# A second query chunk and part of the output projection between the steps of a cross-attention

### Which function is being tuned?

```python
def memory_cross_attention(h, m, w_q, w_kv, w_o):      # S=512 tokens, M=256 memory rows, D=1024
    q = (h @ w_q).reshape(B, S, 4, 256)
    kv = (m @ w_kv).reshape(B, M, 2, 4, 256)
    logits = jnp.einsum('bshd,bmhd->bhsm', q, kv[:, :, 0]) * 256 ** -0.5
    p = jax.nn.softmax(logits, axis=-1)
    o = jnp.einsum('bhsm,bmhd->bshd', p, kv[:, :, 1]).reshape(B, S, D)
    return o @ w_o

    ...
    x = x + memory_cross_attention(hx, m, w_xq[l], w_xkv[l], w_xo[l])
    hf = rms_norm(x, norm_ffn_g[l])
    x = x + moe_ffn(hf, ...)        # logits = hf @ w_router + b_router; top 4 of 32 experts
```

### What was edited?

Only the first query chunk is computed ahead of the steps. The second one (96 matmuls) is issued in portions of 16 behind steps 0 to 5; then the first column chunk of the output projection (96 matmuls) in portions of 4 behind steps 9 to 11 and 13 to 15, 12 behind the last value product, the rest after it. Up to step 8 all logits use bank 4 and all transposes bank 5; later odd steps use banks 1 and 3. The splits of the four `xo` units stand behind steps 2, 4, 8 and 10 on ScalarE and VectorE. The bias preparation on VectorE is moved ahead of the steps, with its buffers elsewhere. The second column chunk of the projection runs by token tile, with the router's transposes and logits of earlier tiles inside, and the splits of the first four expert units are spread in another way.

```diff
-LOGITS = (0, 0, 1, 2)
+LOGITS = (0, 2, 4, 6)
+XO_PREPS = (2, 4, 8, 10)
+CROSS_FILLS = tuple(16 * min(it + 1, 6) + 4 * min(max(it - 8, 0), 3) + 4 * min(max(it - 12, 0), 3)
+                    + 12 * min(max(it - 16, 0), 1) for it in range(18))
+CROSS_LOGITS = tuple(1 if st > 8 and st % 2 else 4 for st in range(XH * TT))
+XO_FIRST = ([(k, t) for k in range(6) for t in (0, 1)] + [(k, t) for t in (2, 3) for k in range(6)]
+            + [(k, t) for k in (6, 7) for t in range(TT)])
+CROSS_TURNS = tuple(3 if st > 8 and st % 2 else 5 for st in range(XH * TT))
...
 # ScalarE
-            for ch in OF["xq"]:
-                read_chunk(ch, lambda i, b: s.activation(qxT[:, 4 * ch.c + i, :], b, ACT.Copy, scale=MEM ** -0.5),
-                           held_back=2 * ch.c)
+            read_chunk(OF["xq"][0], lambda i, b: s.activation(qxT[:, i, :], b, ACT.Copy, scale=MEM ** -0.5),
+                       held_back=RING)
...
+            act.wait_ge(bias3_ready, 1)
             for it in range(XH * TT + 1):
...
+                if it == 6:
+                    act.wait_ge(unit_used, OF["xq"][1].end_unit)
+                    read_second_q(0).then_inc(tile_emptied, 1)
+                    read_second_q(1).then_inc(tile_emptied, 1)
+                if it == 7:
+                    read_second_q(2)
+                    read_second_q(3).then_inc(act_emptied, 1)
-                if st % TT == TT - 1 and st >= TT:
+                if st % TT == 2 and st > TT:
                     cross_out(st // TT - 1)
+                if it in XO_PREPS:
+                    prep_to(xo_unit + XO_PREPS.index(it) + 1)
...
+            prep_to(DENSE_UNITS + 2)
             square_ffn(0)
...
+            turned_x(2)
+            prep_to(DENSE_UNITS + 3)
             square_ffn(3)
             store_residual(3)
-            turned_x(2)
             turned_x(3, 1)
+            prep_to(DENSE_UNITS + RING)
             store_hf(3)
...
 # VectorE
-            prep_to(OF["xq"][-1].end_unit + RING - 2)
+            prep_to(OF["xq"][-1].end_unit)
+            # the bias preparation, unchanged, from behind the steps
             for it in range(XH * TT + 1):
...
-                if st % TT == TT - 1 and st >= TT:
+                if st % TT == 2 and st > TT:
                     cross_out(st // TT - 1)
+                if it in XO_PREPS:
+                    prep_to(xo_unit + XO_PREPS.index(it) + 1)
...
+            prep_to(DENSE_UNITS + 2)
+            for t in range(3):
+                dve.wait_ge(xo_tiled, t + 1)
+                add_x(t)
+                scale_hf(t)
+            router_logits(0)
+            router_logits(1)
             dve.wait_ge(unit_used, OF["xo"][-1].end_unit)
             add_x(3)
-            prep_to(DENSE_UNITS + 3)
...
 # TensorE
-            for ch in OF["xq"]:
-                dense(ch, hxThi, hxTlo, True, (turn_lo, (KT + KT // 2, 2 * KT)))
-            pe.wait_ge(act_emptied, OF["xq"][-1].emptied)
+            dense(OF["xq"][0], hxThi, hxTlo, True, (turn_lo, (KT + KT // 2, 2 * KT)))
+            pe.wait_ge(act_emptied, OF["xq"][0].emptied)
+            def cross_fill():     # yields after each matmul: xq chunk 1, then the parts XO_FIRST of xo chunk 0
...
             def cross_logits(st):
                 h, qt = st // TT, st % TT
-                if st >= 2:
-                    pe.wait_ge(xexp, st - 1)
+                if st >= 1 and st != 9:
+                    pe.wait_ge(xexp, st if st < 9 else st - 1)
+                if st == 2 * TT:
+                    pe.wait_ge(tile_emptied, 4 * len(FILL) + 2)
+                if st == 9:
+                    pe.wait_ge(act_emptied, OF["xq"][1].emptied)
...
+                cross_fill_to(CROSS_FILLS[it])      # the end of each step
+            cross_fill_to(CHUNK_MMS + 3 * len(XO_FIRST))
...
+            pe.wait_ge(xpT_ready, XH * TT)
+            pe.wait_ge(xo_lo, 2 * XH)
+            xo_second(0, range(KT))
+            xo_second(1, range(KT))
+            turn_tile(0)
+            xo_second(2, range(KT))
+            pe.wait_ge(wr_scaled, 1)
+            turn_tile(1)
+            tile_logits(0)
+            xo_second(3, range(KT // 2))
             turn_tile(2)
-            tile_logits(0)
             tile_logits(1)
+            xo_second(3, range(KT // 2, KT))
+            tile_logits(2)
             turn_tile(3)
-            tile_logits(2)
             tile_logits(3)
```

More of the change, by code:

```diff
@@ L234, in build @@
         junk_x = at("junk_x", 200, [P, D])
-        qxT = at("qxT", 176, [P, KT, T])
+        qxT = at("qxT", 144, [P, KT, T])
         pT = at("pT", 192, [P, 2, 2, T])
         ex = at("ex", 200, [P, 4, MEM])
-        braw = at("braw", 144, [96, 3 * D])
+        braw = at("braw", 182, [96, 3 * D])
         bias3 = at("bias3", 176, [96, 3 * D], BF16)
-        btmp = at("btmp", 184, [96, 3 * D], BF16)
+        btmp = at("btmp", 194, [96, 3 * D], BF16)
         junk_ffn = at("junk_ffn", 192, [P, D])
@@ L410, in build @@
         out_mean, out_rstd = sem("out_mean"), sem("out_rstd")
-        out_first, xo_first, xo_third = sem("out_first"), sem("xo_first"), sem("xo_third")
+        out_first, xo_tiled = sem("out_first"), sem("xo_tiled")
         first_sel_ready, first_ps, first_ready = sem("first_sel_ready"), sem("first_ps"), sem("first_ready")
@@ L622, in _ @@
             pool.dma_start(X[:, :, :], A["x"][0].rearrange("(t p) d -> p t d", p=P)).then_inc(x_again, 16)
-            pool.wait_ge(turned, 3 * KT)
             for n in range(3):
@@ L1026, in _, with read_second_q @@
             prep_to(OF["out"][-1].end_unit + RING)
-            for ch in OF["xq"]:
-                read_chunk(ch, lambda i, b: s.activation(qxT[:, 4 * ch.c + i, :], b, ACT.Copy, scale=MEM ** -0.5),
-                           held_back=2 * ch.c)
+            read_chunk(OF["xq"][0], lambda i, b: s.activation(qxT[:, i, :], b, ACT.Copy, scale=MEM ** -0.5),
+                       held_back=RING)
+            def read_second_q(i):
+                return s.activation(qxT[:, 4 + i, :], ps[:, OF["xq"][1].bank + i, :], ACT.Copy, scale=MEM ** -0.5)
             def cross_out(h):
@@ L1034, in cross_out @@
                     act.wait_ge(xo_ps, 2 * h + j + 1)
-                    s.activation(oThi[:, 2 * h + j, :], ps[:, 4 + j, :], ACT.Copy).then_inc(xo_hi, 1)
+                    s.activation(oThi[:, 2 * h + j, :], ps[:, 6 + j, :], ACT.Copy).then_inc(xo_hi, 1)
+            xo_unit = OF["xo"][0].first_unit
+            act.wait_ge(bias3_ready, 1)
             for it in range(XH * TT + 1):
@@ L1040, in _ @@
                     act.wait_ge(xneg, it + 1)
-                    s.activation(ex[:, it % 4, :], ps[:, it % 2, 0:MEM], ACT.Exp, bias=xst[:, it % 4, 0:1],
+                    s.activation(ex[:, it % 4, :], ps[:, CROSS_LOGITS[it], 0:MEM], ACT.Exp, bias=xst[:, it % 4, 0:1],
                                  accum_out=xst[:, it % 4, 1:2]).then_inc(xexp, 1)
@@ L1049, in _ @@
                         act.wait_ge(xo_ps, 2 * (h - 1))
-                    s.activation(pT[:, h % 2, :, qt * P:(qt + 1) * P], ps[:, 2 + st % 2, 0:MEM].rearrange(
+                    s.activation(pT[:, h % 2, :, qt * P:(qt + 1) * P], ps[:, CROSS_TURNS[st], 0:MEM].rearrange(
                         "p (k q) -> p k q", k=2), ACT.Copy).then_inc(xpT_ready, 1)
-                if st % TT == TT - 1 and st >= TT:
+                if it == 6:
[6 more added lines that the diff above has]
+                if st % TT == 2 and st > TT:
                     cross_out(st // TT - 1)
+                if it in XO_PREPS:
+                    prep_to(xo_unit + XO_PREPS.index(it) + 1)
             cross_out(XH - 1)
-            prep_to(OF["xq"][-1].end_unit + RING)
-            act.wait_ge(bias3_ready, 1)
             def square_ffn(t):
@@ L1079, in turned_x @@
                 s.activation(xT[:, t % 2, 0:4 * banks, :].rearrange("p k n -> p (k n)"),
-                             ps[:, 4 + 2 * (t % 2):4 + 2 * (t % 2) + banks, :].rearrange("p b n -> p (b n)"), ACT.Copy
-                             ).then_inc(xT_ready, 1)
+                             ps[:, 2 * t:2 * t + banks, :].rearrange("p b n -> p (b n)"), ACT.Copy).then_inc(xT_ready, 1)
+            prep_to(DENSE_UNITS + 2)
             square_ffn(0)
+            store_residual(0)
+            store_hf(0)
+            turned_x(0)
             square_ffn(1)
-            store_hf(0)
+            store_residual(1)
             store_hf(1)
-            store_residual(0)
-            store_residual(1)
-            turned_x(0)
             turned_x(1)
             square_ffn(2)
-            prep_to(DENSE_UNITS + 1)
+            store_residual(2)
             store_hf(2)
-            store_residual(2)
-            prep_to(DENSE_UNITS + RING)
+            turned_x(2)
+            prep_to(DENSE_UNITS + 3)
             square_ffn(3)
             store_residual(3)
-            turned_x(2)
             turned_x(3, 1)
+            prep_to(DENSE_UNITS + RING)
             store_hf(3)
@@ L1477, in _ @@
```

(157 more changed lines are left out.)

### What does the profiler show before the change?

One profiled execution on the slowest core, in us unless ns is written; L12 is line 12 of the kernel. 1 busy time (PEld: TensorE's weight loads), 2 busy tenths in 40 slices (PEclk: granted clock), 3 DMA queues, 4 the chain that ended last, 5 costly groups with the idle time before them and its releaser, 6 DMA issues.

```text
span 1760.9 us, 22457 instructions
## 1 busy us (share of the span) xinstructions
PE 1655.7 (94%) x7739; PEld 1302.7 (74%) x7739; DVE 1342.4 (76%) x1184; ACT 1123.2 (64%) x1030; POOL 652.0 (37%) x480
## 2 busy tenths in 40 slices
PE   7999999999989898999999999999999999999993
PEld 5877767889866576877777777777777777777772
DVE  5444563426343569999999999999999999999992
ACT  4135565234323245777887887888878888888882
POOL 5002221000000025436455455456456456456542
PEclk9999999999999998999999999999999999999996
DMA  9321121424441138999999999999999999999993
GB/s 319 103 92 65 61 82 60 151 78 146 161 122 48 60 128 286 392 387 398 396 399 402 399 400 400 402 402 399 401 400 399 403 395 400 403 398 394 400 368 105
DMA packets 93730, 493.11 MB, mean 280 GB/s; under 512 B 10461, under 2 KB 10530, under 8 KB 44426
## 3 DMA queue, kind: packets, MB, share of 16 engines
q1 hardware_dynamic: 82368, 459.30, 65.8%
q0 software_dynamic: 9824, 28.05, 6.1%
q10 hardware_dynamic: 1482, 5.01, 0.7%
HBM read 476.44 MB, written 20.38 MB: 282 GB/s over the span
## 4 chain that ended last, share of the span: by engine, by line
PE 45%; DVE 26%; issue 15%; ACT 6%; DMA 5%; POOL 0%; DVEq 0%; SPq 0%; ACTq 0%; POOLq 0%
DVE wlo L1549 18%; PE ps L1826 7%; PE ps L1828 7%; PE ps L1827 7%; PE ps L2225 5%; ACT whi L1114 4%; DMA raw<-in_w_down 4%; PE ps L2303 3%; PE ps L2279 2%; DVE glu L1589 2%; PE ps L1949 2%; PE ps L1951 2%; PE ps L1953 2%; DVE lin L1591 1%; PE ps L1976 1%
## 5 line engine op out<-in xcount | busy, mean ns | idle before, releaser
L1549 DVE TENSOR_TENSOR wlo<-raw,whi 128x2048 fp32r<-128x2048 f32 x380 | 847.2, 2284 | 31.1 <-ACT whi L1114 30.4
L1114 ACT ACTIVATE whi<-raw 128x2048 fp32r<-128x2048 f32 x380 | 716.0, 1913 | 96.1 <-DMA raw<-in_w_gu 56.2
L700 POOL TENSOR_TENSOR mark<-ident 1x1 f32<-1x1 f32 x32 | 158.2, 4945 | 344.6 <-ACT ybuf L1156 223.4
L1275 DVE TENSOR_TENSOR wlo<-raw,whi 128x2048 fp32r<-128x2048 f32 x52 | 119.4, 2319 | 147.4 <-ACT whi L846 147.4
L701 POOL DMA_INDIRECT moe_rows<-ybuf,ycur x32 | 205.2, 6413 | 6.7 <-issue 6.7
L2279 PE MATMUL ps<-whi,xhi 128*128 128x512 f32 x544 | 151.7, 401 | 11.1 <-DVE xlo L1554 11.1
L2279 PE MATMUL ps<-wlo,xhi 128*128 128x512 f32 x544 | 146.6, 391 | 0.0
L2279 PE MATMUL ps<-whi,xlo 128*128 128x512 f32 x544 | 146.5, 391 | 0.0
L846 ACT ACTIVATE whi<-raw 128x2048 fp32r<-128x2048 f32 x52 | 98.1, 1917 | 72.2 <-DVE branch L1426 30.2
L2225 PE MATMUL ps<-whi,xhl 128*128 128x512 f32 x480 | 132.3, 397 | 9.7 <-DVE xhl L1559 9.4
L2279 PEld LDWEIGHTS ps<-whi,xhi 128*128 128x128 f32 x544 | 100.8, 190 | 38.8 <-issue 17.4
(11 more groups left out here) (383 smaller groups left out, 3060.3 us busy)
## 6 DMA issues: line engine op xcount, KB each, us to landing
raw<-in_w_gu SPq DMA_DIRECT2D x256, 1024.0 KB, 9.8
raw<-in_w_down SPq DMA_DIRECT2D x128, 1024.0 KB, 8.3
raw<-in_w_in SPq DMA_DIRECT2D x14, 1024.0 KB, 9.9
raw<-in_w_gate SPq DMA_DIRECT2D x8, 1024.0 KB, 5.0
raw<-in_w_xkv SPq DMA_DIRECT2D x8, 1024.0 KB, 5.0
raw<-in_w_attn_up SPq DMA_DIRECT2D x4, 1024.0 KB, 4.9
raw<-in_w_out SPq DMA_DIRECT2D x4, 1024.0 KB, 5.6
raw<-in_w_xq SPq DMA_DIRECT2D x4, 1024.0 KB, 6.8
```

The source lines that it names most:

```text
L700: g.tensor_tensor(mark[:, 0:1], ident[0:1, 0:1], ident[0:1, 1:2], ALU.add)
L1114: s.activation(his[m % DEPTH], raws[m % RAWS], ACT.Copy).then_inc(hi_done, 1)
L1275: v_.tensor_tensor(wlo[:, u % RING, :], raw[:, u % RING, :], whi[:, u % RING, :].bitcast(F32), ALU.subtract).then_inc(lo_done, 1)
L1549: v_.tensor_tensor(los[m % DEPTH], raws[m % RAWS], his[m % DEPTH].bitcast(F32), ALU.subtract).then_inc(lo_done, 1)
```

### What were the times without the change?

| | before |
|---|---|
| median time of three runs | 1763.04 us (1760.1 to 1766.2) |
| span of the profiled execution; its own time is among the runs above | 1760.9 us |
| PE busy | 1655.7 us, 94% |
| DVE busy | 1342.4 us, 76% |
| ACT busy | 1123.2 us, 64% |
| DMA, mean over the span | 280 GB/s |
| chain that ended last | PE 45%, DVE 26%, issue 15%, ACT 6%, DMA 5% |

### Did it help?

Slower: a run takes 1.2% more time than it did.

The changed kernel takes 1785.24 us (1784.49 to 1785.52, four runs) beside 1763.42 us of the kernel before: a ratio of 1.0118, 95% interval 1.0102 to 1.0134, slower by 21.8 us. The profiled execution's span is 1783.4 us beside 1760.9.

The account below looks back on a forecast made before the run. TensorE was taken to set the pace of the 123 us stage: about 109 us of work, gaps growing from 14 to about 26 us, so routing about 11 us later, plus about 1.5 for one more split: 1774 us, range 1760 to 1781.

Parts of the forecast that it names:

- That no work is removed and that nearly all of the delay reaches the end: Whole changed stage: the change moves no work away; expert loads wait for the first gather, so nearly all delay reaches the end.
- That the splits in series open gaps because the next maximum waits behind them: Between attention steps: four weight splits, 1.86 us on ScalarE then 2.25 on VectorE, in series, hold up the next maximum.
- The sizes forecast for the four gaps: TensorE at steps 2 and 4: about 2.3 us of gap each; at steps 8 and 10: about 5 and 4 us.
- The sum of gaps, 26 us in place of 14: TensorE, second query chunk to last router logit: gaps total about 26 us in place of 14, routing ends about 11 later.
- the first step: Start of the attention steps: the serial first step adds 1.3 us of TensorE gap.
- the halves of head outputs: In the attention steps: the halves of head outputs add about 4 us of TensorE gap.
- reading the second query chunk: Behind steps 6 and 7: reading the second query chunk there costs about 4 us of gap.
- query evacuation and the last router turn: In the changed stage: query evacuation and the last router turn together add 3 us of gap.
- That 132 matmuls go into the gaps at 0.226 us each, and a value product takes 3.44: TensorE in the stage: 96 + 36 matmuls fill gaps at 0.226 us each; four value products take 3.44 us each.
- One split more behind the router, about 1.5 us: Behind the router: one more split keeps VectorE busy beside the first gather, costing about 1.5 us.
- That the time could end on the other side because the splits slip under fill matmuls: Between steps: splits hidden, clock full, gaps 8 us, time about 1757 us; chance of faster by over 0.3%: 0.16.

### Why was the prediction too low?

The forecast was 1774 us, 11 more than before, with 1781 as the upper end; the change cost 21.8. The main cause of the measured outcome: four splits of weight units, ScalarE's half and VectorE's half in series (1.9 + 2.3 us), stand between the attention's steps, open gaps of 1.86, 1.87, 3.69 and 3.61 us on TensorE, and TensorE runs at its lower clock for a while behind them. With the splits done on GpSimd and all else as changed, the kernel took 1770.2 us: 15.1 of the 21.8 us gone. In what follows the stage is the stretch from the moment when ScalarE begins to read the first query chunk to the last router logit on VectorE: 123.4 us before, 145.0 after.

- **That no work is removed and that nearly all of the delay reaches the end:** right. TensorE ran 7739 matmuls in both kernels. The stage grew by 21.7 us, the time of the whole kernel by 21.8.
- **That the splits in series open gaps because the next maximum waits behind them:** right. With VectorE's half moved one step later alone, the kernel took 1775.5 us, 9.7 less than the changed one, and both early gaps vanished. The sizes forecast for the four gaps, 2.3, 2.3, 5 and 4 us, came out as 1.86, 1.87, 3.69 and 3.61, 2.6 us less in all.
- **The sum of gaps, 26 us in place of 14:** the difference was right (12, carried on as 11), the levels were not, and some luck is in it. TensorE's idle time in the stage rose from 10.6 to 22.7 us, by 12.1. Both levels were set more than 3 us too high, and the terms erred both ways: the first step 1.3 us for a gap of 2.45, the halves of head outputs 4 for at most 2.8, reading the second query chunk 4 for 3.4, query evacuation and the last router turn 3 for 3.1. The 14 of before held some 4 us in which TensorE was not idle but slow, and that was the hint that was missed: the granted clock read 0.96 in the stretch from 552 to 592 us and 0.74 from 592 to 598.5.
- **That 132 matmuls go into the gaps at 0.226 us each, and a value product takes 3.44:** this step failed. These are prices read where the granted clock was 1.00, 2.4 GHz, and the sum has TensorE's work at the same length before and after: in it a longer gap costs its own length and nothing behind it. Behind the gaps the fill matmuls started 0.43 us apart, two value products took 4.84 and 4.96 us, and the granted clock was 0.50 to 0.84 over whole stretches. TensorE's busy time in the stage rose from 112.6 to 122.2 us for the same 512 matmuls. These 9.6 us are nearly the whole miss of 10.8. With matmuls of no use laid into seven of the gaps, and the waits left in place, the clock stayed at 1.00 there and the stage went from 145.0 to 137.3 us. The whole kernel gained only 4.1 us from that (1781.1), so the runs show a price of the lower clock of 7.7 us in the stage and of 4.1 in the end-to-end time; what took back the difference is open.
- **One split more behind the router, about 1.5 us:** the size fits. From the mark of the chosen experts to the expert order VectorE took 43.8 us (674.09 to 717.86) in place of 42.3 (653.87 to 696.17), with seven splits in it in place of six; no run took that one split away.
- **That the time could end on the other side because the splits slip under fill matmuls:** at 16 matmuls half a split does; a whole one, with its second half behind the first, does not. Nor did the clock stay full between the steps.

What remains with the splits gone, 7 us over the kernel before, was not taken apart by a run. The stage was 5.0 us longer there, 2.4 us of it idle time and 2.7 busy time of TensorE; its trace shows waits of 2.45 us for the first exponential and of 1.90 and 1.45 us for steps that share one bank and for the reading of the second query chunk, and a granted clock of 0.50 behind the latter.

On the clock, the Trainium skill, "TensorE: Matmul & The Clock Gate", section "HAM oscillation — how this bites in real kernels", describes a loop in which bursts of matmuls alternate with waits, so that each burst starts at the lower clock again; there the waits are for DMA. The trace agrees for most gaps of the changed kernel: 0.62, 0.77, 0.84 and 0.50 in the stretches behind them, 1.00 where they were filled. It does not for all: in the kernel before, the clock stayed at 1.00 behind gaps of 2.11 and 2.10 us. What tells the two kinds apart was not tested.

### What carries over to other kernels?

Work laid into the gaps of a dependent chain can cost more than it saves, through what comes with it. Here the splits that feed the matmuls stood on the two engines that the softmax goes through. To put them on an engine that the chain doesn't use, or one half per step where the filler covers it, gave back 15.1 and 9.7 us. Even so neither kernel was faster than the one before: with the splits off the chain 6.9 us were still lost, so the new order of the steps did not pay by itself here. A gap on TensorE has two prices: its own length and, if the clock falls, the matmuls behind it at the lower clock. Whether it falls has to be read from the trace. If the granted clock of a stretch is below 1.00 before the change, idle time worked out as span less work is too large.

### What did the runs show of the hardware?

- Gaps of 1.86 and 1.87 us, each behind 7 us or more of work at the upper clock, were followed by a stretch at 1.2 GHz: the fill matmuls behind the first of them started 0.43 us apart from 555.0 to 556.7 us, and 0.23 apart after that. Gaps of 2.11 and 2.10 us in the kernel before were not: the clock read 1.00 from 573 to 583 and from 583 to 592 us. The length of a gap alone did not decide it.
- bf16 matmuls of 256 columns that nobody uses kept the clock at 1.00 through the waits in which they lay.
- GpSimd split a 128x2048 unit with 1.9 to 2.5 us for the high part and 4.5 us for the remainder; the first remainder, which ran beside VectorE's bias preparation, took 7.58 us. VectorE was slower at that time as well: the last instruction of that preparation took 6.04 us in place of 1.75 in the changed kernel, the one before it 4.95 in place of 3.35.
